# Where the 24 adaLN steps of a fused two-block transformer kernel are dealt out

**Profiler page.** How to read it: one execution, slowest core, us unless ns; L and a number is a source line. 1 busy time by engine, 2 the same in 40 slices (tenths; PEclk the granted TensorE clock), 3 DMA queues, 4 the chain that set the end, 5 groups by cost and what they waited for, 6 DMA issues and landing times.

```text
span 1497.5 us, 22118 instructions
## 1 busy us (share of the span) xinstructions
PE 1275.0 (85%) x8336; PEld 1116.4 (75%) x8336; DVE 811.2 (54%) x1600; ACT 588.1 (39%) x1045; POOL 53.5 (4%) x57
## 2 busy tenths in 40 slices
PE   3899998987976799999998989997777898696886
PEld 3899887887965698988897968894334677685486
DVE  3565544557845765565665444426775432754653
ACT  3774345342211143433333336634433222443442
POOL 0000000001112000000000000000000000010000
PEclk9899999988978799999999979997886899588998
DMA  6254443432321253378865722230000122022020
GB/s 229 96 176 158 130 148 112 133 113 84 106 78 53 77 181 118 113 264 294 300 229 195 264 76 95 99 104 24 1 1 0 57 85 85 28 71 70 1 85 29
DMA packets 46809, 170.80 MB, mean 114 GB/s; under 512 B 5200, under 2 KB 5840, under 8 KB 46064
## 3 DMA queue, kind: packets, MB, share of 16 engines
q1 hardware_dynamic: 46080, 165.58, 32.4%
q0 software_dynamic: 624, 3.80, 0.7%
HBM read 168.31 MB, written 1.05 MB: 113 GB/s over the span
## 4 chain that ended last, share of the span: by engine, by line
PE 65%; issue 14%; DVE 12%; ACT 4%; POOL 0%; ACTq 0%; DVEq 0%; POOLq 0%
PE lin L976 15%; PE lin L977 14%; PE lin L978 14%; PE sum_bank L1032 4%; PE o_bank L1080 3%; PE lin L990 3%; PE lin L992 3%; PE lin L991 2%; PE sum_bank L1045 2%; DVE w_lo L1360 1%; ACT w_hi L1184 1%; DVE stat L1587 1%; PE score L1103 1%; PE score L1008 1%; PE score L1060 1%
## 5 line engine op out<-in xcount | busy, mean ns | idle before, releaser
L1360 DVE TENSOR_TENSOR w_lo<-w_raw,w_hi 128x1024 fp32r<-128x1024 f32 (+1 forms) x264 | 319.5, 1213 | 324.0 <-ACT w_hi L1184 302.9
L1184 ACT CAST w_hi<-w_raw 128x1024 fp32r<-128x1024 f32 (+1 forms) x264 | 270.5, 1037 | 164.0 <-PE lin L978 130.8
L976 PE MATMUL lin<-XH,w_hi 128*128 128x256 f32 x448 | 133.6, 298 | 1.1 <-DVE w_lo L1360 0.7
L1032 PEld LDWEIGHTS sum_bank<-ones,sqr 128*128 128x128 f32 x528 | 84.5, 237 | 65.8 <-ACT sqr L1213 58.2
L977 PE MATMUL lin<-XL,w_hi 128*128 128x256 f32 x448 | 130.9, 292 | 0.0
L1032 PE MATMUL sum_bank<-ones,sqr 128*128 128x2 f32 x528 | 83.9, 276 | 54.9 <-ACT sqr L1213 48.4
L978 PE MATMUL lin<-XH,w_lo 128*128 128x256 f32 x448 | 130.6, 291 | 0.0
L976 PE MATMUL lin<-NH,w_hi 128*128 128x256 f32 x416 | 120.3, 289 | 0.0
L977 PE MATMUL lin<-NL,w_hi 128*128 128x256 f32 x416 | 117.6, 283 | 0.0
L978 PE MATMUL lin<-NH,w_lo 128*128 128x256 f32 x416 | 117.5, 283 | 0.0
L976 PEld LDWEIGHTS lin<-XH,w_hi 128*128 128x128 f32 x448 | 90.3, 202 | 4.9 <-issue 4.8
(11 more groups left out here) (325 smaller groups left out, 3108.6 us busy)
## 6 DMA issues: line engine op xcount, KB each, us to landing
w_raw<-in_ada SPq DMA_DIRECT2D x48, 512.0 KB, 5.7
w_raw<-in_w_out SPq DMA_DIRECT2D x24, 512.0 KB, 3.3
w_raw<-in_gate SPq DMA_DIRECT2D x22, 512.0 KB, 6.2
w_raw<-in_up SPq DMA_DIRECT2D x22, 512.0 KB, 3.8
w_raw<-in_ffn_out SPq DMA_DIRECT2D x16, 512.0 KB, 4.1
w_raw<-in_q SPq DMA_DIRECT2D x16, 512.0 KB, 3.3
w_raw<-in_z SPq DMA_DIRECT2D x16, 512.0 KB, 3.2
w_raw<-in_k SPq DMA_DIRECT2D x10, 512.0 KB, 3.3
```

What stands on the lines that cost most here:

```text
L976: nc.tensor.matmul(bank[:, 0:W], wh, moving(H, kk), start=first, stop=False)
L1032: last = nc.tensor.matmul(sum_bank[:, 2 * tt:2 * tt + 2], sqr[:, s["m"] % 2, tt * P:(tt + 1) * P], ones[:, 0:2], start=(s["k"] == 0 and tt ...
L1184: scal.copy(w_hi[:, i % HL, 0:n], raw[:, tile["i"] % RAW, 0:n]).then_inc(w_hi_ready, 1)
L1360: vec.tensor_sub(w_lo[:, i % HL, 0:n], raw[:, tile["i"] % RAW, 0:n], w_hi[:, i % HL, 0:n].bitcast(F32)).then_inc(w_lo_ready, 1)
```

**Old kernel.**

- median of 2 runs: 1498.02 us
- profiled execution, its span: 1499.34 us, 1497.5 us
- TensorE busy, VectorE, ScalarE: 85%, 54%, 39% of the span
- adaLN matmuls: 640.1 to 747.4 us (128), 777.7 to 853.5 us (64)
- 680 to 720 us (gate and up): TensorE busy, granted clock, DMA share: 40.00 of 40 us, 1.00, 0.83
- 820 to 862 us (feed-forward's output): the same: 42.00 of 42 us, 1.00, 0.75
- 864.8 to 868 us: the same: 0.70 of 3.2 us, 1.00, 0.59
- 868 to 875 us (sums of the final norm's result): the same: 6.86 of 7 us, 0.52, 0.00
- 875 to 880 us: the same: 1.22 of 5 us, 0.50, 0.00
- 880 to 885 us (first tile of `q_2`): the same: 4.70 of 5 us, 0.50, 0.00
- 885 to 892 us: the same: 7.00 of 7 us, 0.98, 0.00

**Task.**

```python
# end of the first block
hn = rmsnorm(h, norm_ffn_g[l])
gu = hn @ w_ffn_in[l]
h = h + (silu(gu[..., :FFN_HIDDEN]) * gu[..., FFN_HIDDEN:]) @ w_ffn_out[l]
return rmsnorm(h, final_norm_g)

# start of each layer of the second block (c and c_ctx are the two streams)
m = silu(cvec) @ ada_w[i] + ada_b[i]            # (1024,) @ (1024, 3072)
shift, scale, gate = split(m, 3)
h = rms_norm(x, pre_g[i]) * (1.0 + scale) + shift
...
x = x + gate * rms_norm(y, post_g[i])
```

**Patch.** Of the 16 adaLN steps among the gate and up tiles 8 stay, in every second tile; the 8 in the output projection stay; 8 go into the final norm, one between each multiplication of the final norm and the square of its result. `adaT` gets two halves and another place, so that a second group can be copied before the first is transposed; the last two transposes go into `q_2`, behind its third and fifth tile, and the first goes to the end of the gate and up tiles.

```diff
-        adaT = slab("adaT", 0, [512])
+        adaT = slab("adaT", 2, [2, 512], F32, SLAB // 2)
...
         for t in range(FT):
-            if 2 <= t < 2 + 2 * DT:
+            if 2 <= t < 2 + 2 * DT and t % 2 == 0:
                 ada_some(1)
-            if t == 2 + DT + 1:
+            elif t == 2 + 2 * DT + 1:
                 ada_turn(0)
-            elif t == 2 + 2 * DT + 1:
-                ada_turn(1)
             lin_step("gate", t, DT, True, op4, T, ("silu", None, N4))
...
         N5, _ = residual("ffn_out", operand(FH, FL), FT, None, None, None, ctx_norm, ada_each=1)
-        ada_turn(2)
         bc_step(N5)
         for k in range(DT):
             n_res[0] += 1
             steps.append(("final", {"N": N5, "k": k, "res_n": n_res[0]}))
+            ada_some(1)
             sq_step(NP[0], k, X2[:, k, :], DT, ("res", n_res[0]))
...
             lin_step("q_2", t, DT, True, W2, 2 * T, ("act", Q2))
+            if t in (2, 4):
+                ada_turn(t // 2)
...
             def adaout(s):
 
                 act.wait_ge(ada_used, 2 * DT * (s["g"] + 1))
-                if s["g"]:
-                    act.wait_ge(ada_turned, s["g"])
-                scal.copy(adaT[:, :], ada_bank[s["g"]][:, :]).then_inc(ada_out, 1)
+                if s["g"] >= 2:
+                    act.wait_ge(ada_turned, s["g"] - 1)
+                scal.copy(adaT[:, s["g"] % 2, :], ada_bank[s["g"]][:, :]).then_inc(ada_out, 1)
```

More of the change, by code:

```diff
@@ L1018, in adaturn @@
                 for i in range(4):
-                    last = nc.tensor.transpose(o_bank[:, i * P:(i + 1) * P], adaT[:, i * P:(i + 1) * P], ident[:, :])
+                    last = nc.tensor.transpose(o_bank[:, i * P:(i + 1) * P], adaT[:, s["g"] % 2, i * P:(i + 1) * P], ident[:, :])
                 last.then_inc(ada_turned, 1)
```

**Estimate beforehand.** TensorE was taken to bound the stages that lose steps, transfers the final norm: 1498 - 7.9 + 0.6 + 13 - 1 = 1502.7 us, said as 1503.5 us for half-clock matmuls delaying slots; range 1496 to 1509 us.

**After the run.** The kernel now needs 0.86% more time.

The changed kernel took 1509.94 us (median of 11 runs, 1506.17 to 1514.61) where the kernel before, run beside it, took 1498.52 us. The ratio is 1.0086, with a 95% interval of 1.0072 to 1.0101: 10.8 to 15.1 us slower. A second comparison, in a later batch, gave 1.0072 (1.0059 to 1.0085), which is 0.0072 x 1499 = 10.8 us. 1503.5 us had been forecast.

What follows compares the result with a forecast made beforehand.

Steps and rivals of the forecast that it cites:

- the gain where steps were taken out: Gate and up tiles: eight fewer adaLN steps, each 0.99 us on TensorE's chain, give back 7.9 us.
- the small terms behind the norm: In q_2: a transpose moved from idle time adds 0.6 us; a higher clock in the first tile may return 1 us.
- TensorE isn't idle in the final norm: Final norm: sums run gapless for 6.86 us; the first moved step fits before them, the rest lengthens the chain.
- the term for the final norm: Final norm: 12 tiles of 512 KB, 15.5 us at about 400 GB/s, delay the sums' end and add 13 us.
- half-clock matmuls: Final norm: adaLN matmuls at half clock would delay the slots, so 1503.5 us was said where the terms gave 1502.7.
- 14 us at half the clock: Final norm: what TensorE's moved work alone would add at half clock, against about 7 us at full clock.
- the sum: Whole kernel: 1498 - 7.9 + 0.6 + 13 - 1 = 1502.7 us, the forecast's terms added up.
- The forecast's own product: Final norm: 12 tiles of 512 KB at about 400 GB/s, taken as 15.5 us of transfers.
- The way out that was named: Final norm: new matmuls keep the clock up, sums and q_2's first tile run full speed, only transfers cost: 1496 us.

Runs made afterwards that it cites:

- the second pair: Both kernels, before and changed, run and profiled again without edits in one later batch: 1498.88 us and 1510.66 us, the changed kernel's ratio 1.0072.

**Why the prediction missed.**

**The main cause.** The change moved eight adaLN steps (eight matmuls and two transfers of 512 KB each) into the final norm. There they cost about 17.8 us; among the gate and up tiles they had cost 8.8 us. From the first multiplication of the final norm to the end of the sums of its result the traces show 7.9 us before and 25.7 us after. With the eight steps left out the same stretch took 8.0 us, and the kernel 1491.0 us, 8.8 us faster than before. So the thinning helps, and the new place costs twice what it gives. Two things fill the stage there at the same time: TensorE runs the steps at half its clock (with their transfers left out the stage took 23.1 us), and the transfers don't fit into it (with nearly all of their matmuls left out it took 22.0 us).

**Right: the gain where steps were taken out.** 7.9 us had been forecast, eight times 0.99 us on TensorE's chain. The stage got shorter by 9.4 us (149.8 to 140.4); 0.59 us of it is a transpose that left it, and the rest is 1.1 us for each step, since the first matmul behind a step also takes 0.32 instead of 0.12 us.

**Right, too: the small terms behind the norm.** Two transposes more in the projection `q_2` (1.2 us) and 1 us back from a higher clock in its first tile had been forecast for the stage from there to the last product of `v_2`, 0.2 us in all; it got 0.3 us longer in both pairs of traces. The first tile of `q_2` stayed at half the clock for 3.8 us instead of 5.0 us, which is worth about 0.6 us (an estimate: three matmuls at 0.23 instead of 0.43 us).

**Right: TensorE isn't idle in the final norm, and moving work there lengthens the chain.** In the kernel before TensorE was busy 12.53 of the 20 us from 862 to 882 us, which looks like room. But the sums ran without a gap for 6.86 us on the only chain there was; the gaps stood before and behind them (busy 0.70 of 3.2 us and 1.22 of 5 us).

**Wrong: the term for the final norm, 13 us.** It measured 17.8 us, and this is the step that failed. The forecast took the transfers as the bound: twelve of 512 KB at about 400 GB/s, begun when the first moved step frees its two slots of the ring, with the third weight tile of `q_2` landing 18.5 us behind the broadcast of the norm's factor and 3 us of work behind that. TensorE stood beside it as cheaper, and half-clock matmuls got 0.8 us. In the trace the sums ended 26.3 us behind the broadcast, not 21.5 us. Two things were mis-sized:

- TensorE ran at half the clock for the whole stage. A step took 1.87 us and a sum 0.94 us, and with no transfers at all in the stage it still took 23.1 us, 15.2 us more than before. The forecast named this price, 14 us at half the clock, but only beside the sum; the kernel before already showed a granted clock of 0.52 in this very stretch with TensorE busy 6.86 of 7 us. A row from the stretch itself should have priced the steps, in place of the 0.99 us from a stage at full clock.
- The transfers, with nearly no matmul left in the steps, made the stage 22.0 us long, 14.1 us more than before. In the changed kernel they began 0.8 us later behind the broadcast than forecast, since the first step took 1.87 us; they flowed at 377 GB/s while they were full, not at 400; and the third tile of `q_2` was there 21.6 us behind the broadcast, 3.1 us late. What came behind it took 4.8 us instead of 3: ScalarE's cast, the rest of a whole adaLN step of 1.93 us, the copy of the bank, the last square and the last sum, to 887.02 us. (The forecast's own product was a little short: twelve such transfers at 400 GB/s are 15.7 us, not 15.5, and 400 was not the best rate that the kernel before showed, which was 419 GB/s over 2 us.)

Both bounds are nearly of one length. On the chain TensorE frees two slots of the ring every 2.81 us, which is about what two transfers of 512 KB take at 377 GB/s (2.8 us), and at the end the chain waits for a transfer of `q_2` (4.0 us) and then for one more step and its sum. That a stage with both is longer than either alone is measured (25.7 us against 23.1 and 22.0 us); that it is for this reason is read from the chain.

**Open: the rest of the loss.** The forecast had 5.5 us of loss; the medians give 11.4 and 11.6 us. The changed stages lost 8.2 and 9.2 us in two pairs of traces: the final norm's term was 4.8 us short, 0.8 us of that was allowed for, and the larger gain among the gate and up tiles (9.4 us instead of 8.5 us, the transpose that left them counted in) hid 0.9 us more. The 2.4 to 3.2 us that are left lie outside the changed stages, where the sum had no term. The attention that follows took 206.5 and 209.5 us instead of 204.5 and 204.4 us, with the same work, at a granted clock of 0.70 instead of 0.85 in 100 us of it in the second pair and with nearly the same clock in the first. The other unchanged stages differ by 3 to 5 us from trace to trace in either direction, and in the second pair all unchanged stages together differ by only 0.7 us. The attention was longer in every trace of an edited kernel, also in the one without the eight steps (209.8 us), but that kernel was 8.8 us faster than before by its times, and 8.2 us in its changed stages, so it lost nothing elsewhere. Whether this part of the loss lasts, and what causes it, stays open.

**The order of the splits was not the cause.** The squares did wait for `q_2`'s weights to land, 4.0 us on the chain. With these splits taken up behind the sums, the stage was 2.6 us shorter and the one behind it, to the first `WL` matmul, 2.5 us longer. The kernel took 1509.2 us, 1.0066 times the kernel before, against 1.0072 and 1.0086 for the change itself; the intervals overlap.

**The way out that was named didn't open.** The strongest way to a time that is not slower was that the new matmuls keep the clock up. They had none to keep: the granted clock was 0.72 from 858 to 859 us and 0.50 behind that, and the first moved step began at 860.60 us. Nor did they bring it back: TensorE was busy 16.00 of 16 us at a granted clock of 0.50. The Trainium skill says in "TensorE: Matmul & The Clock Gate", Part 1, that the gate goes by how busy the engine has lately been and that activity releases it. By that rule alone this stage should have come back to the full clock, and this case's trace doesn't agree: 21.48 of 21.5 us busy, still at 0.50, when the transfers were left out. The busy time is the profile's; what the gate itself counts isn't shown by any run here. Nor did any run give the moved steps the full clock, so how much of the 17.8 us the clock makes up wasn't measured; with the transfers alone the stage took 22.0 us.

**What to carry to other kernels.**

Price work that is moved by rows from the stretch it moves to, at the clock that is granted there: on the chain the same eight matmuls took 0.99 us in one stage and 1.87 us in the other. Ask of a stage that looks idle whether its gaps lie where the new work would stand, and whether the work brings its transfers along: 16 transfers of 512 KB take about 21 us at 400 GB/s, which a stage of 8 us doesn't have, and they push back the prefetch of what comes next. Two bounds of nearly one length must both be removed before much is gained: taking the transfers or the steps' matmuls away alone gave back 2.6 and 3.7 us of the 17.8 us in the stage.

**What the runs showed of the hardware.**

- With the transfers left out TensorE stayed at half its clock (granted 0.50) through 21.48 of 21.5 us of work made of matmuls with 32 columns of weights and sums with 2 moving columns. In the changed kernel it did so too (16.00 of 16 us) and was granted the full clock again only within the first tile of `q_2` (1.00 from 896 to 900 us). Among full-size matmuls the same adaLN steps ran at the full clock (granted 1.00 from 680 to 720 us of the kernel before).
- With the DMA engines busy all the time the changed kernel drew 377 GB/s beside the adaLN matmuls of the final norm (868 to 878 us). With nearly no matmul left in the steps, each single microsecond from 867 to 877 us reached 406 to 430 GB/s. A busy TensorE alone doesn't make the difference: the kernel before drew 416 GB/s from 820 to 824 us, its DMA engines full too, with TensorE busy 4.00 of 4 us at the full clock. What does wasn't tried.
- An unchanged stage can differ with the granted clock: the same attention took 204.4 us at 0.85 and 209.5 us at 0.70 over 100 us of it. The clock isn't all of it: at 0.84 another execution took 206.5 us.
